# Down projection with tokens on the output's partitions, and a new order of work at the start of attention, in an encoder block on 8 cores

## The edit

The down projection takes the gated activations as stationary operand and the weight rows as moving operand: output is tokens by channels, 128 tokens by 1024 channels over two banks for each of two token tiles, four banks in all, with the inner block as outer loop. Its norm takes row sums (squares on ScalarE with an accumulated sum). The gain rows are built on one side of the up projection: the sixth adaLN part is summed over partitions by two 512-column matmuls with ones, and VectorE adds the bias row and multiplies by the norm's gain row. x1 is turned on TensorE by 16 transposes and copied by ScalarE. The output is tokens by channels. At the start of attention the scores of the first three pairs no longer wait for the second half of the maxima, use the banks in another order, and the turning of those maxima comes between the first value products; the exponent's table is loaded ahead. Four adaLN parts become three ahead of the up projection, and some w_hi and w_lo of the up projection's first chunks are made earlier.

```diff
@@ -58,7 +58,7 @@
 RING = 5
 PAIRS = NH * NT // 2
 PB, PF = 3, 4
-U_BANKS, U_FIRST = 6, 4
+U_BANKS, U_FIRST, ROWS_AT = 6, 4, 8
 FOLDS_FIRST = 2
 REC_STEPS = 3
 HEAD_STEPS = REC_STEPS + 3
...
@@ -207,8 +208,8 @@
     A_C = A_A + 2 * 22528
     cv = [[at(f"conv_{n}{i}", A_C + (2 * i + j) * 1024, [P, 2, P]) for j, n in enumerate("ab")] for i in range(2)]
     ge = [at(f"gelu{i}", A_C + (4 + i) * 1024, [P, 2, P]) for i in range(2)]
-    y3, y3_sq = at("y3", 0, [P, KD, OWN]), at("y3_sq", 8 * KB, [P, KD, OWN])
-    o_st = at("out_st", 24 * KB, [P, KD, OWN])
+    x1_t, b_gate2, g_post2 = at("x1_t", 0, [P, 2, D]), at("b_gate2", 8 * KB, [P, D]), at("g_post2", 12 * KB, [P, D])
+    y3_sq, y3_g, o_st = at("y3_sq", 16 * KB, [P, 4, FW]), at("y3_gained", 24 * KB, [P, 2, D]), at("out_st", 32 * KB, [P, 2, D])
     ps = es.enter_context(nc.psum_tensor("ps", [P, 8, 512], F32))
...
@@ -254,7 +255,7 @@
     stat_bank = ps[:, 6, 0:T]
     own_stat = ps[:, 4, 0:T]
     row_of = lambda i: min(i * ROWS, GROUP - ROWS)
-    ada_cols = lambda i: ps[:, (7, 6, 0, 1, 2, 3)[i], 320 + KD * i:320 + KD * (i + 1)]
+    ada_cols = lambda i: ps[:, (7, 6, 0, 1, 2, 7)[i], 320 + KD * i:320 + KD * (i + 1)]
     def ada_slot(n):
@@ -293,13 +294,14 @@
         engine.wait_ge(s_wuse, n + 1)
-    def down_done(engine, o):
-
-        ends = [(i + 1) * NP % 8 == 0 for i in range(KD)]
-        if ends[o]:
-            products(engine, W_DN + (o + 1) * NP // 8 - 1)
+    DOWN_BANKS = (6, 2)
+
+    def down_done(engine, tt):
+
+        if tt:
+            products(engine, NW - 1)
         else:
-            engine.wait_ge(s_dn, sum(not e for e in ends[:o + 1]))
+            engine.wait_ge(s_dn, 1)
     class Weights:
@@ -396,10 +398,14 @@
             ada_load(n)
         for n in range(W_B + SLOTS, NW):
             w_load(n)
-        for k in range(0, KD, 2):
-            sp.wait_ge(s_o, k // 4 + k // 2 + 2)
-            sp.dma_start(out[:, k:k + 2], o_st[:, k:k + 2]).then_inc(s_out, 16)
-        sp.wait_ge(s_out, 16 * KD // 2)
+            if n == W_UP + SLOTS:
+                for i, dst in enumerate((b_gate2, g_post2)):
+                    sp.dma_start(dst[:], io["gate2_rows"][i:i + 1].broadcast_to([P, D])).then_inc(s_g2r, 16)
+        for i in range(4):
+            tt, cols = i // 2, slice(i % 2 * FW, (i % 2 + 1) * FW)
+            sp.wait_ge(s_o, i + 1)
+            sp.dma_start(out[:, tt, cols], o_st[:, tt, cols]).then_inc(s_out, 16)
+        sp.wait_ge(s_out, 16 * 4)
     def gpsimd(pool):
@@ -624,7 +630,7 @@
                 act.activation(row, ones[HD:HD + 1, 0:1].broadcast_to([1, NKV * S]), ACT.Copy).then_inc(s_vset, 1)
             if j == NEG_AFTER:
                 neg_max_store(0, range(3))
-        neg_max_store(1, range(2))
+        act.activation(root[:], eps[:], ACT.Exp)
         def o_high(c):
             act.wait_ge(s_of, c + 1)
@@ -638,10 +644,10 @@
             act.wait_ge(s_qk, g + 1)
             if g >= PF:
                 act.wait_ge(s_pv, g - PF + 1)
-            b = 2 * (g % PB)
+            b = 2 * ((g + 1) % PB)
             act.activation(p[:, g % PF], ps[:, b:b + 2, 0:T], ACT.Exp, scale=HD ** -0.5).then_inc(s_exp, 1)
-            if g == 0:
-                neg_max_store(1, range(2, 3))
+            if 1 <= g <= 3:
+                neg_max_store(1, (g - 1,))
         o_high(3)
@@ -655,6 +661,7 @@
             products(act, W_O + o)
             act.activation(y2[:, o, :], ps[:, 4 + o % 2, 0:T], ACT.Copy)
             act.activation(y2_sq[:, o, :], ps[:, 4 + o % 2, 0:T], ACT.Square).then_inc(s_y2q, 1)
+            high.upto(W_O + o + AHEAD + (o < KD - 1))
         act.wait_ge(s_st2, 1)
         act.activation(t_std[:], stat_bank, ACT.Sqrt, scale=1.0 / D, bias=eps[:]).then_inc(s_std2, 1)
         high.upto(W_UP + AHEAD)
@@ -670,6 +677,9 @@
         for k in range(KD):
             act.wait_ge(s_hn, 2 * (k // 2) + 2)
             act.activation(h_hi[:, k, :], h_f[:, k, :], ACT.Identity, bias=mod[:, SHIFT2, k:k + 1]).then_inc(s_hhi, 1)
+        for tt in range(2):
+            act.wait_ge(s_xT, tt + 1)
+            act.activation(x1_t[:, tt, :].rearrange("p (b n) -> p b n", b=2), ps[:, 4 + 2 * tt:6 + 2 * tt, :], ACT.Copy).then_inc(s_x1t, 1)
         for i in range(2 * NP):
@@ -686,14 +696,16 @@
                 gelu(act, c - 1)
         gelu(act, NP - 1)
         act.activation(root[:], eps[:], ACT.Sqrt)
-        act.wait_ge(s_gain, 4)
-        for o in range(KD):
-            high.upto(W_DN + NP * (o + 1) // 8 + AHEAD)
-            down_done(act, o)
-            act.activation(y3[:, o, :], ps[:, 4 + o % 2, 0:OWN], ACT.Copy, scale=gain[:, 3, o:o + 1])
-            act.activation(y3_sq[:, o, :], ps[:, 4 + o % 2, 0:OWN], ACT.Square).then_inc(s_y3q, 1)
-        act.wait_ge(s_st4, 1)
-        act.activation(t_std[:, 0:OWN], stat_bank[:, 0:OWN], ACT.Sqrt, scale=1.0 / D, bias=eps[:]).then_inc(s_std4, 1)
+        high.upto(NW)
+        for tt in range(2):
+            down_done(act, tt)
+            for half in range(2):
+                if half:
+                    act.wait_ge(s_y3g, 2 * tt + 1)
+                act.activation(y3_sq[:, 2 * tt + half, :], ps[:, DOWN_BANKS[tt] + half, :], ACT.Square, accum_out=ss4[:, 2 * tt + half:2 * tt + half + 1])\
+                    .then_inc(s_y3q, 1)
+            act.wait_ge(s_ss4, tt + 1)
+            act.activation(std4[:, tt:tt + 1], ss4[:, 2 * tt:2 * tt + 1], ACT.Sqrt, scale=1.0 / D, bias=eps[:]).then_inc(s_std4, 1)
     def gelu(act, c):
         act.wait_ge(s_cv, 2 * (2 * c + 1))
@@ -705,7 +717,7 @@
     first_unit = lambda j: min(UNITS, max(0, j - UNITS_FROM) * UNITS // (2 * KD - 1 - UNITS_FROM))
     NEG_AFTER = next(j for j in range(2 * KD) if first_unit(j) >= UNITS // 2) + 1
-    NEG_BANKS = ((2, 3, 2), (6, 7, 6))
+    NEG_BANKS = ((2, 3, 2), (7, 7, 7))
     G_ORDER = (0, 1, 2, 3, 4, 5, 7, 6)
     w_scratch = at("sq_scratch", A_A - 4096, [P, D])
@@ -929,11 +941,9 @@
         for j in range(2 * KD):
             for u in range(first_unit(j), first_unit(j + 1)):
                 take_max(u)
-                if u == 2 * TILES - 1:
-                    neg_max(0)
+                if (u + 1) % (2 * TILES) == 0:
+                    neg_max(u // (2 * TILES))
             low.upto(W_G + j + AHEAD)
-        neg_max(1)
-
         def head_out(h, step):
@@ -996,7 +1006,7 @@
             dve.tensor_tensor(mix_y[o % 2][:], mix_a[o % 2][:], mix_f[o % 2][:], ALU.add).then_inc(s_my, 1)
             low.upto(W_B + o + AHEAD + 1)
         y_low(KD - 1)
-        low.upto(W_UP)
+        low.upto(W_UP + AHEAD - 1)
         dve.wait_ge(s_std2, 1)
         dve.reciprocal(t_rstd[:], t_std[:]).then_inc(s_rs2, 1)
@@ -1011,7 +1021,7 @@
             m = dve.scalar_tensor_tensor(x1[:, k, :], y2[:, k, :], gain[:, 2, k:k + 1], xo[:, k, :], ALU.mult, ALU.add)
             if k % 2:
                 m.then_inc(s_x1, 1)
-        for i in (3, 4, 5):
+        for i in (3, 4):
             modulation(i)
         for a in range(2):
@@ -1075,21 +1085,34 @@
             outer_taps(i)
             if q == 1:
                 gated(c)
+            if i == ROWS_AT + 1:
+                dve.wait_ge(s_rows, 1)
+                dve.wait_ge(s_g2r, 16 * 2)
+                of_banks = lambda a: a[:].rearrange("p (b n) -> p b n", b=2)
+                dve.tensor_tensor(of_banks(b_gate2), ps[:, 6:8, :], of_banks(b_gate2), ALU.add).then_inc(s_grow, 1)
+                dve.wait_ge(s_grow, 1)
+                dve.tensor_tensor(g_post2[:], b_gate2[:], g_post2[:], ALU.mult).then_inc(s_grow, 1)
         ff_low(NP - 1)
         low.upto(NW)
-        dve.wait_ge(s_std4, 1)
-        dve.reciprocal(t_rstd[:, 0:OWN], t_std[:, 0:OWN]).then_inc(s_rs4, 1)
-        dve.wait_ge(s_rs4, 1)
-        two = lambda a: a.rearrange("p (a t) -> p a t", a=2)
-        for half in (0, 4):
-            dve.wait_ge(s_y3q, KD)
-            dve.tensor_tensor(y3[:, half:half + 4, :], y3[:, half:half + 4, :], t_rstd[:, 0:OWN].unsqueeze(1).broadcast_to([P, 4, OWN]), ALU.mult)\
-                .then_inc(s_o, 1)
-            dve.wait_ge(s_o, half // 4 * 3 + 1)
-            for k in range(half, half + 4):
-                m = dve.tensor_tensor(two(o_st[:, k, :]), two(y3[:, k, :]), two(x1[:, k, :])[:, :, 1:P + 1], ALU.add)
-                if k % 2:
-                    m.then_inc(s_o, 1)
+        for tt in range(2):
+            down_done(dve, tt)
+            dve.wait_ge(s_grow, 2)
+            for half in (1, 0):
+                cols = slice(half * FW, (half + 1) * FW)
+                if half == 0:
+                    dve.wait_ge(s_y3q, 2 * tt + 1)
+                dve.tensor_tensor(y3_g[:, tt, cols], ps[:, DOWN_BANKS[tt] + half, :], g_post2[:, cols], ALU.mult).then_inc(s_y3g, 1)
+            dve.wait_ge(s_y3q, 2 * tt + 2)
+            dve.tensor_tensor(ss4[:, 2 * tt:2 * tt + 1], ss4[:, 2 * tt:2 * tt + 1], ss4[:, 2 * tt + 1:2 * tt + 2], ALU.add).then_inc(s_ss4, 1)
+            dve.wait_ge(s_std4, tt + 1)
```

(109 more changed lines are left out.)

## The program it belongs to

```python
mod = (c_act @ w_ada[l] + b_ada[l])[:, None, :]
shift1, scale1, gate1, shift2, scale2, gate2 = jnp.split(mod, 6, axis=-1)
h = rms_norm(x, mix_pre_g[l]) * (1.0 + scale1) + shift1
z = h @ w_in[l]
...
y_attn = block_attention(q, k, v) @ w_attn_branch[l]      # 8 query heads, 2 key heads of 64
y_four = fourier_mix(f) @ w_fourier_branch[l]
y = (g_a * y_attn + g_f * y_four) @ w_out[l]
x = x + gate1 * rms_norm(y, mix_post_g[l])

h = rms_norm(x, ffn_pre_g[l]) * (1.0 + scale2) + shift2
u = depthwise_conv_centred(h @ w_up[l], conv_w[l], conv_b[l])   # 1024 -> 2 x 2816
a, bval = jnp.split(u, 2, axis=-1)
y = (jax.nn.gelu(a, approximate=True) * bval) @ w_down[l]        # 2816 -> 1024
x = x + gate2 * rms_norm(y, ffn_post_g[l])
```

## Where the time went without the edit

| what | profile |
|---|---|
| TensorE matmul / weight load busy | 586.9 us (88%) / 555.0 us (83%) |
| VectorE / ScalarE / GpSimd busy | 421.6 (63%) / 330.2 (49%) / 62.6 us (9%) |
| chain that ended last | TensorE 68%, VectorE 12%, DMA 8%, ScalarE 7%, issue 3% |
| up projection, 480 to 600 us | TensorE busy 20.00 of every 20 us, clock 1.00, DMA 164 to 185 GB/s |
| down products L85, L86, L87 with ff | 176 records each, mean 288, 281, 281 ns |
| down statistics L1100, 128x256 | 16 records for 8 matmuls, 4.8 us busy |
| scores for the maxima L1239, 128x512 | 72 records, mean 402 ns |
| negated maxima turned, L1251 | 18 records for 9 transposes, 3.3 us busy |
| w_hi on ScalarE, w_lo on VectorE | 1051 and 1279 ns a chunk |
| spans of the cores | 656.4 to 668.7 us |

### Profiler output for the unedited kernel

One profiled execution on the slowest core, in us unless ns is written; L12 is line 12 of the kernel. 1 busy time (PEld: TensorE's weight loads), 2 busy tenths in 40 slices (PEclk: granted clock), 3 DMA queues, 4 the chain that ended last, 5 costly groups with the idle time before them and its releaser, 6 DMA issues.

```text
span 668.7 us, 10024 instructions; the slowest of 8 cores (656.4 to 668.7 us)
## 1 busy us (share of the span) xinstructions
PE 586.9 (88%) x4066; PEld 555.0 (83%) x4066; DVE 421.6 (63%) x627; ACT 330.2 (49%) x583; POOL 62.6 (9%) x33
## 2 busy tenths in 40 slices
PE   0599479889979889979999999997899999999993
PEld 0389478776978888869999998996899999999992
DVE  1559463573897289873674577066698888874324
ACT  5654453453465652345544425433666666674420
POOL 0005420000001233211010012200000000000000
PEclk9998658777878799989999999978999999999997
DMA  8994881160650163263656234420555555555521
GB/s 257 286 301 152 266 282 42 35 218 0 198 181 32 64 217 99 98 213 132 220 179 200 64 127 158 158 63 1 189 189 181 179 178 189 186 178 172 182 72 63
DMA packets 28559, 103.63 MB, mean 155 GB/s; under 512 B 3937, under 2 KB 4706, under 8 KB 27106
## 3 DMA queue, kind: packets, MB, share of 16 engines
q1 hardware_dynamic: 28514, 103.00, 47.3%
HBM read 101.94 MB, written 1.05 MB: 154 GB/s over the span
## 4 chain that ended last, share of the span: by engine, by line
PE 68%; DVE 12%; DMA 8%; ACT 7%; issue 3%; SPq 1%; DVEq 0%; ACTq 0%
PE ps L85 16%; PE ps L86 16%; PE ps L87 16%; PE ps L1305 8%; DMA x_pair<-in_x_pairs 5%; PE ps L1100 2%; PE ps L1290 2%; PE ps L1291 2%; DMA w_st<-in_w_stream 2%; PE ps L1239 2%; DMA xt_st<-in_x_t 2%; PE ps L1110 2%; ACT w_hi L318 1%; DVE xt_lo L824 1%; DVE ada_acc L726 1%
## 5 line engine op out<-in xcount | busy, mean ns | idle before, releaser
L321 DVE TENSOR_TENSOR w_lo<-w_st,w_hi 128x1024 fp32r<-128x1024 f32 x90 | 114.2, 1279 | 64.2 <-ACT w_hi L318 64.0
L85 PE MATMUL ps<-h_hi,w_hi 128*128 128x260 f32 x480 | 138.7, 289 | 7.5 <-DVE h_lo L1031 4.8
L86 PE MATMUL ps<-h_lo,w_hi 128*128 128x260 f32 x480 | 137.6, 287 | 0.0
L87 PE MATMUL ps<-h_hi,w_lo 128*128 128x260 f32 x480 | 136.9, 285 | 0.0
L318 ACT ACTIVATE w_hi<-w_st 128x1024 fp32r<-128x1024 f32 x106 | 110.7, 1051 | 13.1 <-DMA w_st<-in_w_stream 12.8
L85 PEld LDWEIGHTS ps<-h_hi,w_hi 128*128 128x128 f32 x480 | 92.1, 192 | 10.5 <-issue 5.6
L86 PEld LDWEIGHTS ps<-h_lo,w_hi 128*128 128x128 f32 x480 | 92.0, 192 | 1.5
L87 PEld LDWEIGHTS ps<-h_hi,w_lo 128*128 128x128 f32 x480 | 92.3, 192 | 0.0
L1305 PE MATMUL ps<-p,v 128*128 128x260 f32 x256 | 66.2, 382 | 0.0
L321 POOL TENSOR_TENSOR w_lo<-w_st,w_hi 128x1024 fp32r<-128x1024 f32 x16 | 38.2, 2385 | 298.2 <-ACT w_hi L318 298.2
L1125 PE MATMUL ps<-pos,fold 128*128 128x132 f32 x256 | 41.5, 334 | 25.0 <-DVE fold L788 25.0
(11 more groups left out here) (196 smaller groups left out, 1230.1 us busy)
## 6 DMA issues: line engine op xcount, KB each, us to landing
w_st<-in_w_stream SPq DMA_DIRECT2D x106, 512.0 KB, 3.5
ada_ring<-in_w_ada SPq DMA_DIRECT2D x32, 512.0 KB, 5.0
x_pair<-in_x_pairs SPq DMA_DIRECT2D x8, 1024.0 KB, 11.7
xt_st<-in_x_t SPq DMA_DIRECT2D x16, 512.0 KB, 5.4
ada_early<-in_w_ada SPq DMA_DIRECT2D x12, 512.0 KB, 8.3
ada_st<-in_w_ada SPq DMA_DIRECT2D x4, 512.0 KB, 10.7
pos<-in_pos SPq DMA_DIRECT2D x1, 1056.0 KB
x_own<-in_x_own SPq DMA_DIRECT2D x1, 1040.0 KB, 15.3
```

The lines of the kernel that those rows point to most:

```text
L85: pe.matmul(out, w_hi, x_hi, start=first, stop=False)
L86: pe.matmul(out, w_hi, x_lo, start=False, stop=False)
L87: return pe.matmul(out, w_lo, x_hi, start=False, stop=last)
L321: self.engine.tensor_tensor(w_lo[u][:], w_st[u][:], w_hi[u][:], ALU.subtract)\
```

## Timing with the edit

New time over old: 0.984, so faster.

The changed kernel took 656.0 us (median of four executions, 655.8 to 659.96), the kernel before 666.8 us (median of four): the ratio is 0.984 with a 95% interval of 0.981 to 0.987. That is 10.8 us less, inside the range of the prediction and 3.3 us above its likeliest value.

The account below looks back on a forecast made before the run. TensorE's own time and its waits were taken to bound the kernel. Terms 3.6 + 2.5 - 1.7 - 0.7 + 2.8 + 2.6 + 4.5 = 13.6 us, plus 1 us for clock, took 667.3 to 652.7 us, range 646 to 660.

Parts of the forecast that it names:

- Start of attention: From last gate column to first value product: scores written early, table loaded early, transposes moved between value products; saving 3.6 us.
- The 0.9 us: At the start of attention: full TensorE time that the nine transposes of the maxima would cost, about 0.9 us.
- Between the sub-layers: 64 one-column records take 10.19 us on the chain, four adaLN parts of which one goes; saving 2.5 us.
- The extra 1 us: Behind the shorter gap between the sub-layers: a higher clock may add 1 us of saving.
- The two row sums: New sums over 512 columns, reckoned as four statistics' worth of columns; cost 1.7 us.
- The 0.7 us: Early in the up projection: extra copies on ScalarE and VectorE, cost perhaps 0.7 us.
- the stall of 6 us by VectorE: In the up projection: VectorE, with row work and w_lo, stalls it by 6 us; with 0.25 us products, about 664 us.
- Down projection: 264 products of 512 columns replace 528 of 256, saving 2.8 us; six statistics go, saving 2.6 us.
- The statistics' share: In the down projection: six statistics of about 0.43 us inside the stage go; saving 2.6 us.
- The term for wider products: In the down projection: 528 products take 62.8 us, 264 of 512 columns 60.0 us; saving 2.8 us.
- Tail: Behind the last down products: 9.1 us to the last sum's end become about 4.6 us; saving 4.5 us.
- The first half's work in front of the second's: At the tail: the first token half's work stands in front of the remaining steps, within about 4.6 us.

## Looking back

### Why the prediction was right, and where its terms were off

The forecast was 652.7 us, with a range of 646 to 660; the kernel takes 656.0 us where 666.8 us stood before, ratio 0.984 (0.981 to 0.987). The sign, the range and the places were right: TensorE's own time and the stretches in which it waits set the end. The forecast held a gain of over 2% the likelier (0.56 against 0.42), and it came to 1.6%. The main cause is a sum of four savings on that path, none of them over 5 us: 4.8 us at the tail, 3.7 us in the down projection, 3.4 us between the sub-layers and 2.9 us at the start of attention (medians of the eight cores' stages), with 1.7 us of new work against them. That makes 13.1 us, read behind the last gate column; the whole time fell by 10.8. That the sum of the stages came within 1.5 us of the forecast 14.6 us is in part luck, as terms that were up to 1.7 us too high and others that were up to 0.9 us too low partly cancel.

- **Start of attention: forecast 3.6 us, 2.9 us on the median.** The forecast had the first value product earlier by three steps: scores written early, transposes moved between value products, and the exponent's table loaded early. The first two were right: 6.70 us from the last gate column to the first exponent became 2.85. The table load was not a saving: it takes 1.28 us directly in front of the first exponent in both kernels, and now follows a weight conversion. So the first value product came 4.1 us behind the last gate column on the profiled core, where 3.4 had been reckoned. The 0.9 us that the nine transposes were to cost came to 1.0 us: attention took 84.92 us instead of 83.96, and three groups of value products stand 1.0 us further apart in all. With only this part undone the stretch from the last gate column to the last exponent took 2.7 us more, but the whole time stayed at 655.9 us.
- **Between the sub-layers: forecast 2.5 us, 3.4 us measured.** The forecast took a quarter of the 10.19 us in which the profiled core did four adaLN parts, as if all parts were equally long. They are not: 16 one-column records took 1.7 us at a granted clock of 1.00 (2.4 GHz) and 3.2 to 3.4 us at 0.50 (1.2 GHz). On all eight cores of the kernel before, the clock had fallen to 0.50 by the third part and the fourth took 3.2 us, also on the profiled core. So leaving one out saves a part at the low clock, and not the mean of four. With the sixth sum put back and all else kept, the stage took 17.22 us against 13.80 without it. The extra 1 us that the forecast gave to a higher clock behind the gap did not come: from the root of the statistic to the first convolution step it was 17.01 us before and after.
- **Up projection: forecast -1.7 and -0.7 us.** The two row sums cost what was reckoned: 120.12 became 121.84, and on core 1 the product behind them starts 1.7 us late. The 0.7 us were put on extra copies on ScalarE and VectorE; these cost nothing that shows, and the stall of 6 us by VectorE, named as the strongest way to a slower time, did not come. **What was missed is the DMA queue.** The bias row and the gain row, 512 KB each, were issued in front of weight chunks which TensorE needs a few microseconds later, and on three of the eight cores the stage took 123.0 to 123.7 us. With both loads issued 12 chunks later it took 121.8 us on every core and the kernel 653.7 us (ratio 0.980, 0.976 to 0.983). How much of the time this delay makes up is open: in the profile of the changed kernel the slowest core, at 654.1 us, is a delayed one, but the next, at 654.0 us, is not.
- **Down projection: forecast 2.8 + 2.6 = 5.4 us, 3.7 us measured.** The statistics' share was right: six of them put back made the stage 2.4 us longer. The term for wider products was too large: 2.8 us were forecast. It took 0.227 us for a 512-column product, from the length of a pair, 0.62 us, less a record's mean of 0.40. But the second record of that very pair is 0.39 us long, and the two start 0.232 us apart; in the down projection they start 0.233 us apart, 264 in 61.6 us. A misreading of 0.006 us, taken 264 times, is 1.6 us. With the same products in pieces of 256 columns the stage took 1.05 us longer, so that is what the width is worth; 0.2 us of the 3.7 belong to neither and stay open. The Trainium skill ("TensorE: Matmul & The Clock Gate", section "Back-to-back issue gap") gives columns divided by 2.4 GHz plus about 2.5 ns as the distance of isolated matmuls, and about 131 ns at 512 columns for a sustained stream. By its formula, an estimate, products of 256 and 512 columns would stand 109 and 216 ns apart, and the traces have 119 and 233; the 131 ns do not hold for these products, and the measurement decides. By the formula the width would have saved about 0.7 us of the stage, again an estimate, and it saved 1.05.
- **Tail: forecast 4.5 us, 4.8 us measured.** Right for the reason given, VectorE's and ScalarE's chain behind the last product, which had a 1.8 us reciprocal and two 1.2 us products over 128x1024 and now has steps on one column. The first half's work in front of the second's counted as reckoned: with the halves complete 1.4 us nearer to each other, the end came 1.5 us later.

In sum the measured stages are 1.5 us short of the forecast 14.6 us: 1.7 us in the down projection, 1.0 us for the clock and 0.7 us at the start of attention too much, against 0.9 us in the gap, 0.7 us for the copies and 0.3 us at the tail too little. A further 2.3 us lie between the 13.1 us of the stages and the 10.8 us by which the time fell. They are not a matter of the slowest core alone: the mean of the cores' spans was 659.2 us over seven later executions of the kernel before and 649.3 us over the four of the changed one, 9.9 us less. So some of the stages' gain is missing on the mean core too. The likely place is ahead of the last gate column, which the cores reached after 280.4 to 285.2 us on average in the eight profiles; it stays open whether that is so, and why.

### What to carry to other kernels

When a change touches several stages, read each stage between fixed events on all cores; here most stages' medians repeated within 0.1 us, while the cores' arrival at the first of them spread by 15 us and a 2.7 us effect did not show in the total. Then compare their sum with the total: here 2.3 us are missing, and a gain in a stage is not yet a gain in the time. A load that is added to an ordered queue should stand where the stream behind it has slack, as it delays what follows. Work that is left out is worth what its last, slowest part cost, and not the mean: one of four equal sums saved 3.4 us where a quarter of their time was 2.5. To take statistics out from between products saved 2.4 us and twice the columns for each product 1.05 us: count what leaves the engine first, then the overhead of each instruction.

### What the runs showed of the hardware

On all eight cores of both kernels the granted clock fell to half while TensorE was busy without a gap, within the rows of one-column products. The windows of the kernel before on core 4 (window, length, busy us of TensorE's matmuls and weight loads, VectorE, ScalarE, GpSimd, then granted clock, DMA share, GB/s):

```profile
438.00:441.00 3.00, 3.00 (x27) 2.94 (x27) 1.88 (x2) 1.42 (x2) 0.00 (x0) 1.00 0.59 175
441.00:444.00 3.00, 3.00 (x20) 3.00 (x20) 2.93 (x5) 0.00 (x0) 0.00 (x0) 0.66 0.00 0
444.00:447.00 3.00, 3.00 (x16) 3.00 (x15) 2.97 (x9) 1.98 (x4) 0.00 (x0) 0.50 0.00 0
```

The sums run from 438.4 to 448.7 us. Their four groups of 16 records took 1.70, 1.79, 3.31 and 3.20 us, and the statistic behind them (128x260, 16 records) 5.5 us, most of it still at half clock; the products of 260 columns ahead of the sums, 0.12 us apart, had run at a clock of 1.00. This makes such sums dearer than their first microseconds show. That the single column is what lowers the clock is not shown, as no run replaced these products by wider ones in this place.
